# A two-branch decoder trunk on eight cores: tokens between instruction streams, convolution diagonals on GpSimd, and separate buffers in the GLA chunk loop

## The chip, the cores and the metric

The kernel runs on all 8 NeuronCores of one Trainium2 chip, one batch element of 4096 tokens on each core. The cores exchange nothing. The metric is the time of the slowest core for the whole call, in microseconds (us). Engines are named as the profile names them: PE is TensorE, DVE is VectorE, ACT is ScalarE, POOL is GpSimd, SP is SyncE, which here only issues transfers.

## The reference: what is computed

Two layers run one after the other on a residual stream h of width 1024. Each layer does:

```
u = RMSNorm(h);  proj = u @ w_in            # 1024 -> 8224: z, xBC, dt, q, k, v, g, a_lr, merge gates
xBC = silu(causal_conv4(xBC));  x, B, C = split(xBC)
y_ssd = group_rmsnorm((ssd_chunked(x, dt, B, C, chunk=128) + d*x) * silu(z))    # 16 heads of 64, state 128
log_a = log_sigmoid(a_lr @ w2 + b) / 16
y_gla = rmsnorm(gla_chunked(q, k, v, log_a)) * silu(g)                          # 4 heads, key 128, value 256
h = h + W_out( sigmoid(g0) * (y_ssd @ Wb0) + sigmoid(g1) * (y_gla @ Wb1) )
```

Both branches carry a state from chunk to chunk. After the second layer the output is RMSNorm(h) for the real tokens (16 meta tokens precede them).

## The kernel before, in words

Tokens are cut into chunks of 128. The 33 chunks of a core form 11 tiles of three chunks (N = 384 tokens), and the function `tile_layer(ti, l)` runs 22 times: 11 tiles by 2 layers. Weights are read once in float32 through the POOL queue during tile 0, cast to bf16 on the way, and stored to a scratch tensor; from tile 1 on, SP loads them from there, in groups of 1024 x 512, into three slots. `next_w` issues the load of the group two ahead.

Every instruction is recorded by `A(engine, fn, reads, writes)`. Dependencies come from the keys in `reads` and `writes`. A dependency on an earlier instruction of the same engine also becomes a wait, except on PE. Each engine executes its own instructions strictly in the order in which they were committed.

The parts of a layer, in order:

- A: for each chunk c: sum of squares of h (ACT, L679, into a scratch `sqj`), power -0.5 (POOL, L683), scaling into `ub` (DVE, L686), eight transposes (PE, L690), copy to `uT` (DVE, L692).
- B and C: the small projections, then the 16 blocks of xBC (PE L734, ACT evacuation L736). POOL copies the convolution's history (L740, L741).
- E, the convolution: it is done on PE, with diagonal matrices as one operand. `gen_diag(blk)` writes four diagonals of 128x128 for a block, one for each tap (DVE, L748), into a ring `DG` of four blocks. Three times a group of four blocks gets its diagonals and is then used; the matmuls over token-major output are L757 and L760, those over channel-major output L779 and L782. Each result goes through tanh on ACT (L666) and a DVE product (L667).
- P2: two recorded streams are merged. Stream H holds the SSD recurrence for chunks 0, 1, 2. For each chunk it makes `At` (DVE L841), cumulated decays (PE L847, ACT L850), masks and products (DVE L857, L859), the three POOL products `xdt`, `xw`, `xd` (L864 to L868), the output matmuls, squares (ACT L900), power (POOL L904), `yn` (DVE L908, ACT L911), transposes (PE L916), and the state update, whose first part is POOL L922 into `stmp`. Stream F holds the projections z, q, k, v, g (PE L793 to L823).
- P3: two more streams. Stream I holds the GLA recurrence. Before the change it first makes the gate exponents of all three chunks (PE L979 to L983, ACT Exp L985, ACT Ln L989, PE L994, a copy to `x2` L996), and then, chunk by chunk, the exponentials `eg` and `emg` (L1001, L1002), which are the two halves of `stmp`, the products `qtl`, `ktl` (DVE L1004, L1006), scores (PE L1011), outputs (L1029, L1031), squares (ACT L1033), power (POOL L1036), `on` (L1039, the same buffer as `yn`), transposes (L1045), and the state update (PE L1055, DVE L1058 into `stmp`, ACT L1061 to `Gbf`, POOL L1064 to `Sgla`). Stream J is `merge_branch(0)`: gates (PE L946, ACT tanh L948) and branch projection (PE L954, DVE L957).
- P4 and OUT: `merge_branch(1)`, then the output projection (PE L1077) added to h (DVE L1079).
- After the second layer of a tile: final norm (L1100 to L1105) into the one buffer `onorm`, and the store by SP (L1109); SP then loads the next tile's x into h (L1092).

How two streams are merged is the planner's part. A stream is cut into steps by `STEP()`. `merge` repeatedly takes the first step of a stream whose estimated stall is below 0.25, and otherwise the one with the smallest stall. The stall of a step is the sum, over its instructions, of how far each has to wait beyond the moment at which its engine is free in the planner's account:

```
stall += (t - t0) * (1.0 if eng == "pe" else 0.35)
```

So a POOL or SP that has been free for long counts as stall when a step at last uses it. The account uses `est_dur`, for example 0.3 + 0.0016 per element for a POOL product and 0.22 + 0.0009 per element for ACT. The order is fixed at build time. `GIVE(token)` and `NEED(token)` hold a step back until another stream has given the token; `NEED` also ends the current step.

## Time and profile before

| | |
|---|---|
| time before, median of 2 runs | 7409.49 us (7268.45 and 7550.54) |
| profiled execution, its own time | 7146.18 us |
| profiled execution, span of core 0 | 7144.7 us |
| spans of the eight cores | 7127.3 to 7144.7 us |
| mean granted PE clock | 0.766 to 0.768 of 2.4 GHz |
| busy share of the span | PE 63%, DVE 38%, ACT 30%, POOL 15% |

The profiled execution spends 1.5 us outside the span. No engine is busy all the time: the shares are averages over stages with different limits, and what bounds the kernel is found stage by stage. One layer pass takes some 310 us away from tile borders.

### The profile page before, as it was taken

To read this page: it belongs to the slowest core of one execution; us is meant where nothing else is said; L and a number is where in the kernel's file an instruction comes from. 1 tells how busy PE (TensorE), PEld (TensorE's weight loads), DVE (VectorE), ACT (ScalarE), POOL (GpSimd) and SP (SyncE) were. 2 spreads that over 40 slices of the span, in tenths; PEclk is the share of its full clock that TensorE was granted. 3 is DMA by queue.
4 is the path that set the end of the run, shared out by engine and by line. 5 is a ranking of instruction groups with operands and counts; after the bars stand their busy time and mean duration, and the time that the engine had idled before them with its cause. 6 is when DMAs were issued, how large, how long until landed. Compare 5 with 4: busy or idle time off the path is not lost.

```text
span 7144.7 us, 89000 instructions; the slowest of 8 cores (7127.3 to 7144.7 us)
## 1 busy us (share of the span) xinstructions
PE 4505.0 (63%) x28094; PEld 2808.9 (39%) x28094; DVE 2747.7 (38%) x5686; ACT 2128.9 (30%) x4751; POOL 1050.1 (15%) x1054
## 2 busy tenths in 40 slices
PE   4666756566575756666585656667575656656575
PEld 3333434344343434343343434334343434434343
DVE  3333334343433434243433434243334434343333
ACT  1313223232323323332323323232323323232322
POOL 2212021111111111111102111111102111111111
PEclk8777877777787877777787777778787777778787
DMA  6666412212121212212121211212131222212131
GB/s 109 124 134 127 130 59 83 83 66 83 53 107 65 101 65 83 83 54 95 54 107 59 107 60 71 101 54 80 63 113 65 83 77 71 83 53 98 63 112 51
DMA packets 132247, 594.14 MB, mean 83 GB/s; under 512 B 15784, under 2 KB 61488, under 8 KB 69840
## 3 DMA queue, kind: packets, MB, share of 16 engines
q1 hardware_dynamic: 81632, 542.03, 20.6%
q0 software_dynamic: 50160, 46.41, 5.2%
q8 instruction: 240, 3.93, 0.2%
q14 instruction: 215, 1.76, 0.1%
HBM read 571.89 MB, written 62.91 MB: 89 GB/s over the span
## 4 chain that ended last, share of the span: by engine, by line
PE 55%; DVE 19%; issue 10%; ACT 6%; DMA 5%; POOL 4%; DVEq 1%; SPq 0%; ACTq 0%; POOLq 0%
PE pb L734 6%; PE pb L954 6%; PE pb L946 6%; PE pb L847 5%; DVE s_dg L748 4%; PE pb L1077 3%; PE pb L804 3%; PE pb L760 3%; PE pb L813 3%; PE pb L823 3%; PE pb L793 3%; DVE s_yn L908 2%; PE pb L782 2%; DMA s_wb<-w_in 2%; ACT s_sqj L1033 2%
## 5 line engine op out<-in xcount | busy, mean ns | idle before, releaser
L760 PE MATMUL pb<-s_dg,s_xbcT 128*128 128x128 bf16 x3168 | 391.5, 288 | 335.6 <-DVE s_dg L748 335.6
L666 ACT ACTIVATE s_th<-pb 128x512 bf16<-128x512 f32 (+1 forms) x506 | 283.4, 560 | 823.4 <-PE pb L760 464.5
L734 PE MATMUL pb<-s_uT,s_wb 128*128 128x384 bf16 x2816 | 497.1, 342 | 39.6 <-DMA s_wb<-w_in 39.6
L946 PE MATMUL pb<-s_uT,s_wb 128*128 128x384 bf16 x2816 | 481.8, 330 | 43.9 <-DMA s_wb<-w_in 31.6
L954 PE MATMUL pb<-s_xbcT,s_wb 128*128 128x384 bf16 x2816 | 500.1, 338 | 12.9 <-DMA s_wb<-w_br 12.9
L847 PE MATMUL pb<-s_tri,s_At 128*128 128x128 f32 x2112 | 369.4, 349 | 184.4 <-DVE s_At L841 184.4
L760 PEld LDWEIGHTS pb<-s_dg,s_xbcT 128*128 128x128 bf16 x3168 | 307.3, 132 | 391.0 <-issue 391.0
L847 PEld LDWEIGHTS pb<-s_tri,s_At 128*128 128x128 f32 x2112 | 348.5, 259 | 222.6 <-issue 222.5
L748 DVE TENSOR_SCALAR s_dg<-s_identb,s_cw 128x128 bf16<-128x128 bf16 x1408 | 377.6, 284 | 115.0 <-DVE s_dg L748 2.3
L916 PE MATMUL pt<-s_identb,s_yn 128*128 128x128 bf16 x528 | 66.8, 306 | 553.6 <-ACT s_yn L911 553.6
L904 POOL TENSOR_TENSOR s_r<-s_r,s_mhalf 128x4 f32<-128x4 f32 x66 | 67.0, 1014 | 2173.4 <-DVE s_r L903 2173.4
L734 PEld LDWEIGHTS pb<-s_uT,s_wb 128*128 128x128 bf16 x2816 | 284.6, 102 | 257.7 <-issue 92.5
L946 PEld LDWEIGHTS pb<-s_uT,s_wb 128*128 128x128 bf16 x2816 | 277.9, 99 | 240.7 <-issue 64.5
L954 PEld LDWEIGHTS pb<-s_xbcT,s_wb 128*128 128x128 bf16 x2816 | 285.6, 102 | 215.1 <-issue 44.3
L948 ACT ACTIVATE s_gth<-pb 128x384 bf16<-128x384 f32 x352 | 170.5, 491 | 540.8 <-PE pb L946 540.5
L841 DVE TENSOR_SCALAR s_At<-s_strict,s_da_t 128x128 f32<-128x128 f32 x1056 | 309.9, 352 | 29.2 <-PE pb L847 8.5
L690 PE MATMUL pt<-s_identb,s_ub 128*128 128x128 bf16 x528 | 64.2, 298 | 399.5 <-DVE s_ub L686 399.5
L830 DVE SCALAR_TENSOR_TENSOR s_sgT<-s_th,s_gw 128x384 bf16<-128x384 bf16 x176 | 98.2, 558 | 552.4 <-ACT s_th L829 551.2
L1077 PE MATMUL pb<-s_wb,s_qkT 128*128 128x512 bf16 x1056 | 243.3, 392 | 61.3 <-POOL s_qkT L963 45.6
L736 ACT ACTIVATE s_xbcT<-pb 128x384 bf16<-128x384 f32 x352 | 172.9, 491 | 362.7 <-PE pb L734 362.7
L916 PEld LDWEIGHTS pt<-s_identb,s_yn 128*128 128x128 bf16 x528 | 51.4, 138 | 579.6 <-issue 579.6
L961 DVE SCALAR_TENSOR_TENSOR s_t1m<-s_gth,pb 128x384 f32<-128x384 bf16 x176 | 97.6, 554 | 423.3 <-PE pb L954 417.6
(174 smaller groups left out, 8361.3 us busy)
## 6 DMA issues: line engine op xcount, KB each, us to landing
s_wb<-wscr SPq DMA_DIRECT2D x440, 1024.0 KB, 4.8
wscr<-s_wb SPq DMA_DIRECT2D x44, 1024.0 KB, 8.5
s_wb<-w_in POOLq DMA_DIRECT2D x32, 1024.0 KB, 18.7
s_h<-x SPq DMA_DIRECT2D x32, 512.0 KB, 5.4
out<-s_onorm SPq DMA_DIRECT2D x32, 512.0 KB, 2.6
s_wb<-w_br POOLq DMA_DIRECT2D x8, 1024.0 KB, 17.2
s_wb<-w_out POOLq DMA_DIRECT2D x4, 1024.0 KB, 17.0
s_fnw_bc<-fnw SPq DMA_DIRECT2D x1, 512.0 KB
```

The costliest lines, as they stand in the source:

```text
L666: A("act", lambda e: e.activation(out=th[:, 0:ncols], in_=bank_ap, func=AF.Tanh, scale=0.5), reads=[key], writes=[tkey])
L734: A("pe", lambda e, k=k, j=j, wb=wb, bank=bank: e.matmul(bank[:, 0:N], lhsT=wb[:, k, j * 128:(j + 1) * 128], rhs=uT[:, k, :], start=(k == ...
L748: A("dve", lambda e, dg=dg, tap=tap, col=col: e.tensor_scalar(out=dg[:, tap, :], in0=identb[:], scalar1=cw[:, col:col + 1], scalar2=None, ...
L760: A("pe", lambda e, o=o, blk=blk, tap=tap, dg=dg, c=c: e.matmul(o, lhsT=xbcT[:, blk, c * 128 + 1 + tap:c * 128 + 1 + tap + 128], rhs=dg[:, ...
L793: A("pe", lambda e, k=k, c=c, wb=wb, bank=bank: e.matmul(bank[:, :], lhsT=uT[:, k, c * 128:(c + 1) * 128], rhs=wb[:, k, :], start=(k == 0) ...
L804: A("pe", lambda e, k=k, j=j, wb=wb, bank=bank: e.matmul(bank[:, 0:N], lhsT=wb[:, k, j * 128:(j + 1) * 128], rhs=uT[:, k, :], start=(k == ...
L813: A("pe", lambda e, k=k, c=c, wb=wb, bank=bank: e.matmul(bank[:, :], lhsT=uT[:, k, c * 128:(c + 1) * 128], rhs=wb[:, k, :], start=(k == 0) ...
L841: A("dve", lambda e, hh=hh, hd=hd, c=c: e.tensor_scalar(out=At[:, hh, :], in0=strict[:], scalar1=da_t[:, c, hd:hd + 1], scalar2=None, op0= ...
L847: A("pe", lambda e, bank=bank, hq=hq, hh=hh: e.matmul(bank[:, hq * 128:(hq + 1) * 128], lhsT=At[:, hh, :], rhs=tri[:], start=True, stop=True),
L946: A("pe", lambda e, k=k, jj=jj, wg=wg, bank=bank: e.matmul(bank[:, 0:N], lhsT=wg[:, k, jj * 128:(jj + 1) * 128], rhs=uT[:, k, :], start=(k ...
L954: A("pe", lambda e, k=k, jj=jj, wbr=wbr, bank=bank: e.matmul(bank[:, 0:N], lhsT=wbr[:, k, jj * 128:(jj + 1) * 128], rhs=xbcT[:, b * 8 + k, ...
L1077: A("pe", lambda e, k=k, c=c, wo=wo, bank=bank: e.matmul(bank[:, :], lhsT=qkT[:, k, c * 128:(c + 1) * 128], rhs=wo[:, k, :], start=(k == 0 ...
```

## The change

- `gen_diag` runs on POOL instead of DVE, as a two-operation `tensor_scalar`.
- In part A the scaling into `ub` runs on ACT instead of DVE. The squares that went to the scratch `sqj` now go to buffers that are written later anyway: `ub` in part A and in the final norm, `yn` in stream H, `on` in stream I. `sqj` is gone.
- Stream I makes the gate exponents chunk by chunk, directly ahead of their use. `eg` and `emg` read PSUM directly; the copy to `x2` is gone. `e1`, `eg`, `emg` and `on` are buffers of their own. `Sgla` is updated in place, without `stmp`, and has one key for each half.
- The set `given` is kept from the first merge to the second, and stream F, H, I and J carry more tokens ("q", "k", ("v", c), "g", "Fdone", "ysT").
- The two halves of the PSUM ring change places between the streams. `gth` is one buffer for both branches.
- The final norm is written in place into h and stored from there, with one semaphore for each chunk; `onorm` is gone.
- The planner's estimate for a POOL `tensor_scalar` is 0.1 + 0.0015 per element. `MARK` and the logs issue nothing.

```
-                    A("dve", lambda e, ...: e.tensor_scalar(out=dg[:, tap, :], in0=identb[:], scalar1=cw[:, col:col + 1], scalar2=None, op0=ALU.mult),
+                    A("pool", lambda e, ...: e.tensor_scalar(out=dg[:, tap, :], in0=identb[:], scalar1=cw[:, col:col + 1], scalar2=0.0, op0=ALU.mult, op1=ALU.add),
                       reads=["identb", "cw"], writes=[dkey])
...
-                A("act", ...: e.activation(out=sqj[:], in_=h[:, c, :], func=AF.Square, accum_out=ssq[:, c:c + 1]), ...)
+                ub, ukey = UB.get()
+                A("act", ...: e.activation(out=ub[:], in_=h[:, c, :], func=AF.Square, accum_out=ssq[:, c:c + 1]), ...)
...
-                A("dve", ...: e.tensor_scalar(out=ub[:], in0=h[:, c, :], scalar1=rs[:, c:c + 1], scalar2=None, op0=ALU.mult),
+                A("act", ...: e.activation(out=ub[:], in_=h[:, c, :], func=AF.Copy, scale=rs[:, c:c + 1]),
...
-                A("act", ...: e.activation(out=e1c, in_=bank[:, :], func=AF.Exp, scale=-1.0), reads=[key], writes=[ek])
+                A("act", ...: e.activation(out=e1[:], in_=bank[:, :], func=AF.Exp, scale=-1.0), reads=[key], writes=["e1"])
+                A("act", ...: e.activation(out=e1[:], in_=e1[:], func=AF.Ln, bias=1.0), reads=["e1"], writes=["e1"])
                 STEP()
-            for c in range(NCH):
-                e1c, ek = ebufs[c]
-                A("act", ...: e.activation(out=e1c, in_=e1c, func=AF.Ln, bias=1.0), reads=[ek], writes=[ek])
...
-                A("act", ...: e.activation(out=x2[:, c, :].bitcast(F32), in_=bankg[:, :], func=AF.Copy), reads=[keyg], writes=[("x2", c)])
...
+                A("act", ...: e.activation(out=eg[:], in_=bankg[:, :], func=AF.Exp, bias=QS_LN), reads=[keyg], writes=["eg"])
+                A("act", ...: e.activation(out=emg[:], in_=bankg[:, :], func=AF.Exp, scale=-1.0), reads=[keyg], writes=["emg"])
+                A("act", ...: e.activation(out=egl[:, :], in_=bankg[...], func=AF.Exp), reads=[keyg], writes=["egl"])
+                NEED("q")
+                NEED("k")
...
-                    A("dve", ...: e.tensor_tensor(out=stmp[:, hs], in0=Sgla[l][:, hs], in1=bank[:, :], op=ALU.add), ...)
+                    A("dve", ...: e.tensor_tensor(out=Sgla[l][:, hs], in0=Sgla[l][:, hs], in1=bank[:, :], op=ALU.add), ...)
...
-            merge([sI, sJ])
+            merge([sI, sJ], given)
...
-                ob, okey = ON.get()
-                A("dve", ...: e.scalar_tensor_tensor(out=ob[:], in0=h[:, c, :], scalar=rs[:, c:c + 1], in1=fnw_bc[:], ...), ...)
+                A("dve", ...: e.scalar_tensor_tensor(out=h[:, c, :], in0=h[:, c, :], scalar=rs[:, c:c + 1], in1=fnw_bc[:], ...), ...)
...
-                A("sp", ...: e.dma_start(out=out_d[r0:r0 + 128, :], in_=ob[:]), reads=[okey], writes=[ok], dma_sem=osem)
+                A("sp", ...: e.dma_start(out=out_d[r0:r0 + 128, :], in_=h[:, c, :]), reads=[("h", c)], writes=[ok], dma_sem=osems[c])
```

## Rows read from the trace of the kernel before

**Rows 1.** Head of the page: span and instructions of the slowest core.

```profile
span 7144.7 us, 89000 instructions; the slowest of 8 cores (7127.3 to 7144.7 us)
```

**Rows 2.** Windows E and P2: length; PE, PEld, DVE, ACT, POOL busy; PEclk; DMA.

```profile
3664.00:3712.00 48.00, 29.28 (x241) 22.38 (x238) 27.78 (x87) 12.08 (x28) 6.15 (x5) 0.72 0.06 23
3712.00:3822.00 110.00, 68.24 (x433) 43.71 (x434) 56.16 (x103) 36.21 (x80) 19.97 (x12) 0.80 0.21 77
```

**Rows 3.** Timeline of E: start us, duration us, engine, line, shapes, count, idle before.

```profile
3665.46 0.27 POOL L741 COPY s_hist<-s_xbcT 128x48 bf16<-128x48 bf16 x1
3666.97 5.07 DVE L748 TENSOR_SCALAR s_dg<-s_identb,s_cw 128x128 bf16<-128x128 bf16 x16
...
3674.81 0.63 PE L760 MATMUL pb<-s_dg,s_xbcT 128*128 128x128 bf16 x4
...
3688.46 7.06 DVE L748 TENSOR_SCALAR s_dg<-s_identb,s_cw 128x128 bf16<-128x128 bf16 x16
3689.10 1.90 POOL L868 TENSOR_TENSOR s_xd<-s_x,s_dskh_bc 128x1024 bf16<-128x1024 bf16 x1
...
3699.98 0.81 PE L782 MATMUL pb<-s_xbcT,s_dg 128*128 128x384 bf16 x4
...
3704.40 5.07 DVE L748 TENSOR_SCALAR s_dg<-s_identb,s_cw 128x128 bf16<-128x128 bf16 x16
...
3712.10 3.27 DVE L841 TENSOR_SCALAR s_At<-s_strict,s_da_t 128x128 f32<-128x128 f32 x16
```

**Rows 4.** POOL by line and form: count, busy us, mean ns, idle before with releasers.

```profile
L1064 POOL TENSOR_SCALAR s_Sgla<-s_stmp,s_egl 128x256 f32<-128x256 f32 x264 | 128.3, 486 | 357.3 <-ACT s_Gbf L1061 206.5 <-DVE s_stmp L1058 117.3 <-POOL s_Sgla L1064 33.4
...
L741 POOL COPY s_hist<-s_xbcT 128x48 bf16<-128x48 bf16 x22 | 5.3, 240 | 2.8
...
L568 POOL COPY s_selN<-s_sel 128x384 bf16<-128x384 bf16 x3 | 1.6, 529 | 8.0 <-DMA s_wmisc<-w_in 7.8
```

**Rows 5.** Timeline of P2 at the end of chunk 0: POOL and DVE together.

```profile
3763.20 1.02 POOL L904 TENSOR_TENSOR s_r<-s_r,s_mhalf 128x4 f32<-128x4 f32 x1 [72.20 <-DVE s_r L903]
3764.18 1.90 POOL L922 TENSOR_TENSOR s_stmp<-s_Sssd,s_cdb 128x1024 f32<-128x1024 f32 x1
3764.33 3.81 DVE L908 TENSOR_SCALAR s_yn<-s_t,s_r 128x256 bf16<-128x256 f32 x2 [1.27 <-POOL s_r L904]
```

**Rows 6.** DVE and ACT by line and form: part A, and a scaled copy.

```profile
L679 ACT ACTIVATE s_sqj<-s_h 128x1024 bf16<-128x1024 f32 x66 | 69.7, 1057 | 350.5 <-DMA s_h<-x 141.8 <-DVE s_h L1079 139.1 <-DVE s_rs L681 26.1
...
L911 ACT ACTIVATE s_yn<-s_t,s_r 128x256 bf16<-128x256 f32 x132 | 64.1, 504 | 307.1 <-DVE s_yn L908 307.1
...
L686 DVE TENSOR_SCALAR s_ub<-s_h,s_rs 128x1024 bf16<-128x1024 f32 x66 | 49.7, 753 | 55.3 <-POOL s_rs L683 55.3
```

**Rows 7.** Timeline of P3, the GLA chain.

```profile
3825.55 1.07 ACT L985 ACTIVATE s_t<-pb 128x512 f32<-128x512 f32 x2
...
3831.88 1.28 ACT L989 ACT_TABLE_LOAD   x1
...
3835.81 1.06 PE L994 MATMUL pb<-s_tri,s_stmp 128*128 128x128 f32 x8
...
3839.73 0.58 PE L1011 MATMUL pb<-s_qtl,s_ktl 128*128 128x128 bf16 x4 [2.86 <-DVE s_ktl L1006]
...
3851.03 2.37 ACT L1061 ACTIVATE s_Gbf<-s_stmp,s_egl 128x256 bf16<-128x256 f32 x4 [5.59 <-DVE s_stmp L1058]
...
3855.97 0.59 PE L1011 MATMUL pb<-s_qtl,s_ktl 128*128 128x128 bf16 x4 [5.63 <-DVE s_ktl L1006]
...
3882.84 3.40 PE L954 MATMUL pb<-s_xbcT,s_wb 128*128 128x384 bf16 x10
```

**Rows 8.** Chain that ended last, at a border between tiles.

```profile
3300.44 2.60 DMA out<-s_onorm
...
3309.45 4.46 DMA s_h<-x
```

**Rows 9.** Timeline of POOL in tile 0: weight loads by its queue.

```profile
108.78 0.87 POOL L640 DMA_DIRECT2D s_wb<-w_in  x1 [5.73 <-DMA wscr<-s_wb]
```

More of the change, by code:

```diff
@@ L297, in est_dur, with MARK @@
             return 0.5
-        SIM = {"free": {e: 0.0 for e in Sched.ENGS}}
+        SIM = {"free": {e: 0.0 for e in Sched.ENGS}, "pebusy": 0.0, "log": [], "dbg": dbg, "mlog": []}
+        def MARK(name):
+            SIM["log"].append((name, max(SIM["free"].values()), SIM["free"]["pe"], SIM["pebusy"]))
         def _lat(d, eng):
@@ L372, in step_stall, with merge @@
             return stall
-        def merge(streams):
+        def merge(streams, given):
             segs = []
@@ L466, in build @@
         stmp = sb("stmp", [128, D])
-        e1 = t1[:, 0:512]
-        l1 = t1[:, 512:1024]
-        eg = stmp[:, 0:512]
-        emg = stmp[:, 512:1024]
-        on = yn
+        e1 = sb("e1", [128, 512])
+        eg = sb("eg", [128, 512])
+        emg = sb("emg", [128, 512])
+        on = sb("on", [128, D], BF16)
         qtl = sb("qtl", [128, 4, 128], BF16)
@@ L475, in build @@
         attm = sb("attm", [128, 4, 128], BF16)
-        gth = [sb("gth%d" % i, [128, 4, N], BF16) for i in range(2)]
+        gth0 = sb("gth0", [128, 4, N], BF16)
+        gth = [gth0, gth0]
         t0m = sb("t0m", [128, 8, N], BF16)
@@ L671, in build @@
         out_keys = []
-        osem = S.new_sem("osem")
+        osems = [S.new_sem("osem%d" % i) for i in range(NCH)]
         xsems = [S.new_sem("xsem%d" % i) for i in range(NCH)]
@@ L834, in tile_layer @@
             REC[0] = sH
-            PB.ring = PBb
+            PB.ring = PBh
             for c in range(NCH):
@@ L937, in tile_layer @@
             PB.ring = PBfull
-            merge([sH, sF])
+            given = set()
+            merge([sH, sF], given)
+            MARK("P3")
             def merge_branch(b):
@@ L947, in merge_branch @@
                               reads=uT_all + [wgkey], writes=[key])
-                        A("act", lambda e, bank=bank, jj=jj: e.activation(out=gth[b][:, jj, :], in_=bank[:, 0:N], func=AF.Tanh, scale=0.5), reads=[key], writes=[("gth", b, jj)])
+                        A("act", lambda e, bank=bank, jj=jj: e.activation(out=gth[b][:, jj, :], in_=bank[:, 0:N], func=AF.Tanh, scale=0.5), reads=[key], writes=[("gth", jj)])
                         STEP()
                     wbr, wbkey = next_w((l, "br", (b, j)))
+                    if b == 0:
+                        NEED("ysT")
                     for jj in range(4):
@@ L957, in merge_branch @@
                             A("dve", lambda e, bank=bank, jj=jj, j=j: e.scalar_tensor_tensor(out=t0m[:, j * 4 + jj, :], in0=gth[0][:, jj, :], scalar=1.0, in1=bank[:, 0:N], op0=ALU.add, op1=ALU.mult),
-                              reads=[key, ("gth", 0, jj)], writes=[("t0m", j * 4 + jj)])
+                              reads=[key, ("gth", jj)], writes=[("t0m", j * 4 + jj)])
                         else:
@@ L968, in tile_layer @@
             REC[0] = sJ
-            PB.ring = PBa
+            PB.ring = PBf
+            NEED("Fdone")
             merge_branch(0)
@@ L990, in tile_layer @@
-            for c in range(NCH):
-                e1c, ek = ebufs[c]
                 bankg, keyg = PB.get()
                 for j in range(4):
-                    A("pe", lambda e, bankg=bankg, j=j, e1c=e1c: e.matmul(bankg[:, j * 128:(j + 1) * 128], lhsT=e1c[:, j * 128:(j + 1) * 128], rhs=tri16[:], start=True, stop=True),
-                      reads=[ek, "tri16"], writes=[keyg])
-                A("act", lambda e, bankg=bankg, c=c: e.activation(out=x2[:, c, :].bitcast(F32), in_=bankg[:, :], func=AF.Copy), reads=[keyg], writes=[("x2", c)])
@@ new lines, in tile_layer @@
+                A("act", lambda e, bankg=bankg: e.activation(out=eg[:], in_=bankg[:, :], func=AF.Exp, bias=QS_LN), reads=[keyg], writes=["eg"])
+                A("act", lambda e, bankg=bankg: e.activation(out=emg[:], in_=bankg[:, :], func=AF.Exp, scale=-1.0), reads=[keyg], writes=["emg"])
+                A("act", lambda e, bankg=bankg: e.activation(out=egl[:, :], in_=bankg[:, :].rearrange("p (j t) -> p j t", j=4)[:, :, 127], func=AF.Exp), reads=[keyg], writes=["egl"])
+                NEED("q")
@@ new lines, in tile_layer @@
+                NEED("k")
+                A("dve", lambda e, cs=cs: e.tensor_tensor(out=qtl[:], in0=qkT[:, 0:4, cs], in1=eg[:].rearrange("p (j t) -> p j t", j=4), op=ALU.mult),
+                  reads=["eg"] + [("qkT", j) for j in range(4)], writes=["qtl"])
+                A("dve", lambda e, cs=cs: e.tensor_tensor(out=ktl[:], in0=qkT[:, 4:8, cs], in1=emg[:].rearrange("p (j t) -> p j t", j=4), op=ALU.mult),
+                  reads=["emg"] + [("qkT", 4 + j) for j in range(4)], writes=["ktl"])
@@ L1022, in tile_layer @@
                 obk = []
+                NEED(("v", c))
                 for hb in range(2):
@@ L1040, in tile_layer @@
                                                                           in1=bc(r4g[:, hb * 2:(hb + 1) * 2].unsqueeze(2), [128, 2, 256]), op=ALU.mult),
-                      reads=[key, "r4g"], writes=[("yn", hb)])
+                      reads=[key, "r4g"], writes=[("on", hb)])
                 STEP()
+                NEED("g")
                 bank, key = PT.get()
```

98 lines of the change are left out of this document (54 added, 44 removed).

## The prediction

> **What bounds the kernel now.** The page gives the span [rows 1], and its busy shares say that no engine fills it, so I went on to the windows of one layer pass. In E, which takes 48 us, PE is busy for 29, DVE for 28 and POOL for 6; in P2, 110 us, PE for 68 and DVE for 56 [rows 2]. Neither stage is at the limit of an engine: both are chains of hand-overs. The timeline of E then shows how DVE and PE alternate. DVE writes 16 diagonals in 5.07 us, PE uses them, DVE's products follow, and only then come the next 16: the batches start at 3666.97 and, two later, at 3688.46 [rows 3]. The reader is to see that a batch costs its own length in full, because the ring holds exactly one batch. In P3 the timeline shows one chain through ACT, DVE, PE and POOL, 16.2 us from chunk to chunk (3839.73 to 3855.97), while stream J's matmuls wait until 3882.84 [rows 7]. The chain at a tile border runs through the store of one result before the next is computed, then through the load of x [rows 8]. So an edit counts by what it does to these chains.
>
> **E: the diagonals on POOL.** What an instruction will take no row shows. POOL's two-operation form takes 0.486 us for 256 elements, a plain copy 0.240 for 48 and 0.529 for 384 [rows 4], which puts a copy of 128 at 0.31. The diagonal has 128 elements: 0.31 to 0.486, and I take 0.36, which is 0.31 plus most of the 0.06 by which the two-operation form exceeds a copy at 256. The four taps of a block write one key, so each waits for the one before; such a wait is 33.4 / 198 = 0.17 us on POOL [rows 4]. A batch is then 16 x 0.36 + 12 x 0.17 = 7.8 us, against 5.07.
>
> Against that, POOL is not behind DVE's products. It can begin at 3665.75, as its history copy ends, 1.2 us before DVE did. It can begin the next batch when the first block has had its last use, 3675.44, which is 3.4 us after the batch's end at 3672.04 [rows 3]. So batches start at 3665.75, 3677.05 and 3688.35, and the third ends at 3696.15. Its first block is free 5.3 us after the end of the batch (3700.79 against 3695.52), so the fourth runs from 3701.5 to 3709.3. Before, the first `At` came 2.63 us after the last diagonal (3709.47, 3712.10); now it would come at 3711.9. Net: -0.2 us, and 0.64 us for each 10 ns of the price: -3.4 at 0.31, +7.9 at 0.486. The Trainium skill (GPSIMD Engine Reference, 3.1 Elementwise — side-by-side cycle accounting) gives one-input work on GpSimd 1.03 cycles an element; by that and the 0.486 the diagonal is an estimated 0.376, and this term +0.8 instead of -0.2.
>
> **P2: what is queued behind the diagonals.** POOL executes in order, so `xdt`, `xw` and `xd` of chunk 0, which ran hidden within E (the last at 3689.10, 1.90 us [rows 3]), now come behind the last diagonal: 5.7 us, of which 3.07 lie after the moment at which DVE is ready for `At`. Their reader is PE, later, and that costs nothing. But DVE suffers beside POOL: two `yn` of 256 elements take 3.81 us next to `stmp` [rows 5], and the third batch of diagonals took 7.06 instead of 5.07 next to `xd` [rows 3]. A DVE instruction slips in between two of POOL's. So `At` loses 3.07 less two instructions of 0.2 (3.27 / 16): +2.6 us, between 0 and 3.1. Nothing covers it: PE goes from `At` through the whole of F without a gap. The Trainium skill (SBUF — State Buffer, Who interferes with whom) calls the port pair of VectorE and GpSimd an exclusive lock, held for a whole instruction; rows 3 and 5 agree, and by the lock alone the term would be its upper bound. It speaks against moving work to POOL as such.
>
> **A: the scaling on ACT.** DVE takes 0.753; ACT takes 1.057 for a plain 1024 and 0.504 for a scaled 256 [rows 6], so I take 1.15 for a scaled 1024. It stands in the chain of each chunk: 3 x 0.4 = +1.2 us. ACT's next square now waits behind it, and is done while PE transposes and DVE copies. Between +0.9 and +1.8.
>
> **P3: exponents chunk by chunk.** For chunk 0 two of three Exp and Ln go ahead of nothing any more. Its Exp is done at 3826.2; table load and Ln (1.28 + 0.6) end at 3828.1; by the planner's rule two gates of J slip in before the exponentials, with their tanh, and tanh takes a table load back (1.28 + 1.0); then two exponentials and the two products, 2.3 us. The scores come at about 3832.7 instead of 3839.73 [rows 7]: -7.0. For chunks 1 and 2 the preparation is now inside the chain. From the end of `Gbf` (3853.40) to the scores it was 2.57 us, with `emg` waiting for `stmp`; now it is Exp 0.6, load 1.28, Ln 0.6, PE 1.06, two exponentials 1.15, a product 0.7 and some 0.75 of hand-overs, 6.15 us: +3.6, and +2.3 for chunk 2, whose table is still there [rows 7]. The sum is -1.1 us, between -3 and +3. In the Trainium skill (ScalarE: Activation LUTs, What ACT_TABLE_LOAD costs) a switch costs about 2.66 us with its drain; the next instruction here starts at once after 1.28, so I keep 1.28. By the page this term would be an estimated 2 x 1.38 = 2.8 us higher, for the two loads that the chain gains.
>
> **The tokens.** Every new token is given in the first merge, so when the second begins nothing is held back by one. What is left of them is that `NEED` cuts steps. The swap of PSUM halves, one `gth`, squares into `ub`, `yn` and `on`, and `Sgla` in place have one answer: the buffers' last readers are many us back, so nothing, and when a reader is late, under 0.5 us.
>
> **Tile border.** The second and third results waited for the store before them, 2.60 us each from issue to landing, and x was loaded at 3309.45 [rows 8]. In place, the products follow each other at 2.2 us (power and hand-overs between), the last ends at 3304.8, and the load is issued near 3305.6. Its new wait, for the store of chunk 0, ended at 3303.04. -3.8 us, 11 times: -42, give or take 10.
>
> **Tile 0.** Its weights come through POOL's queue. The load issued at 108.78 [rows 9], during E, moves behind the 64 diagonals, in both layers. It is needed only some 10 us into P2: 0 to 40 us, near the low end; I take +6 twice, +12.
>
> **The sum.** For 22 passes: E -4, `At` +57, A +26, P3 -24; tile borders -42, tile 0 +12: +25 us on 7146.18, or 7171 (+0.35%). The two timed runs lie 1.7% and 5.7% above the profiled execution, their median at 7409.49; the same ratio gives 7435.
>
> **Rivals.**
> 1. POOL's diagonal is dear. At 0.486 E costs +7.9 instead of -0.2, 22 x 8.1 = 178 us more: 7349, +2.8%, or about 7620 on the median. From 0.45 us on it is over 2%. For it: the fixed part of POOL's instructions is large (0.240 for 48 elements). Against: the copies [rows 4]. With other costs of this sign (loads, late POOL) 22 in 100.
> 2. The planner's order in P2 turns. Chunk 0's power on POOL found POOL idle for 72 us [rows 5]; in the planner's account idle time x 0.35 is stall, and so all of F was taken first, and chunks 1 and 2 run with PE mostly idle. With the diagonals on POOL that idle time shrinks. When F's q blocks come up, some 20 us into P2, POOL has been idle for 42 us before (since 3691.0), stall 14.7, and now for 18, stall 6.3; with 2.7 for the other engines it is 9, while a step of F costs 4 to 6 (its own waits, and 0.35 of SP's idle time when it has a load). F still wins, by some 3. If it did not, F would fill gaps of chunks 1 and 2, at an estimated 20 us a pass: 6770, -5.3%. 7 in 100.
> 3. J enters the gaps of I. With `NEED` the weight load becomes a step of its own, yet it carries some 60 us of SP's idle time x 0.35 = 21, and I's steps mostly under 12. If it were taken, 96 matmuls, some 16 us, would be hidden: -330 us, 6840. 3 in 100.
> 4. POOL is cheap (0.31) and `At` slips through: -70 - 57 against my sum, 7044, -1.4%. 12 in 100, within 2%.
>
> **Chances and range.** A measurement tells about 2% from no change. My case, with its terms' bounds, 56; with rival 4, and the parts of rival 1 that stay below 2%, the middle holds 66. Faster by over 2%: 12 (rivals 2 and 3, and a cheap POOL together with a good P3). Slower: 22. The terms' bounds, not all on one side at once, give -75 to +140 us about. The low end stands on the level of the profiled execution, 7080, the high end on that of the slower run of before, 7550.54 plus some 100: 7650.
>
> **What would show it.** Right: L748's line on POOL at 0.34 to 0.38; E as long as before; the first `At` slowed at the start of P2, with `xdt` to `xd` beside them; scores of chunk 0 some 7 us earlier in P3 and chunk periods near 20 and 18.5 instead of 16.2; two more table loads a pass; J's matmuls still after the last L1055; x loaded 4 us earlier. Wrong: matmuls of L804 to L823 between chunks 1 and 2 of H, or L954 within I (then 2 or 3); a diagonal of 0.45 or more (then 1).

## The result, and the profile after

| | before | after |
|---|---|---|
| median of the runs, us | 7345.17 (10 runs) | 7435.01 (11 runs) |
| ratio of undisturbed runs | 1 | 1.0158 (95% interval 1.0126 to 1.0190) |
| profiled execution, own time / span of core 0 | 7146.18 / 7144.7 us | 7285.52 / 7283.0 us |
| mean granted PE clock, core 0 | 0.768 | 0.753 |

The changed kernel is 1.6% slower, which is within the 2%, and the median of its runs is the forecast of 7435 us. The sum behind the forecast was less good: it had +25 us against the profiled execution, and the slowest core of that execution shows +139. This part looks for the other 114 us. Some 25 of them belong to core 0 alone, since the mean of the eight cores is only 113 us above the kernel before. In some runs the cores of a die show a lower clock and a longer time than in the others: "undisturbed" is said of cores without this, over all runs on record their median is 7145 us before and 7250 us after, and in a profile with such a die I read a core of the other one.

The head of the page after, as in [rows 1], with the busy times of the engines and, by slices, the granted clock:

```profile
span 7283.0 us, 89204 instructions; the slowest of 8 cores (7226.1 to 7283.0 us)
## 1 busy us (share of the span) xinstructions
PE 4636.7 (64%) x28094; PEld 2910.8 (40%) x28094; DVE 2387.2 (33%) x4212; ACT 2222.0 (31%) x4795; POOL 1568.1 (22%) x2462
...
PEclk8777777677777867777787767777787867777787
```

E and the first us of P2, the timeline that answers to [rows 3]. The first three rows are POOL's history copy and first two diagonals; the next two are the starts of the second and the fourth batch, and the others the meeting at `At` (now L859) and the first projection matmul (now L804):

```profile
3741.81 0.23 POOL L750 COPY s_hist<-s_xbcT 128x48 bf16<-128x48 bf16 x1
3742.01 0.38 POOL L758 TENSOR_SCALAR s_dg<-s_identb,s_cw 128x128 bf16<-128x128 bf16 x1
3742.55 0.38 POOL L758 TENSOR_SCALAR s_dg<-s_identb,s_cw 128x128 bf16<-128x128 bf16 x1 [0.17 <-POOL s_dg L758]
...
3753.51 0.38 POOL L758 TENSOR_SCALAR s_dg<-s_identb,s_cw 128x128 bf16<-128x128 bf16 x1 [3.57 <-PE pb L770]
...
3779.36 0.38 POOL L758 TENSOR_SCALAR s_dg<-s_identb,s_cw 128x128 bf16<-128x128 bf16 x1 [6.46 <-PE pb L792]
...
3789.09 1.90 POOL L884 TENSOR_TENSOR s_xw<-s_x,s_wq 128x1024 bf16<-128x1024 bf16 x1
3790.20 4.50 DVE L859 TENSOR_SCALAR s_At<-s_strict,s_da_t 128x128 f32<-128x128 f32 x11
3790.95 1.91 POOL L886 TENSOR_TENSOR s_xd<-s_x,s_dskh_bc 128x1024 bf16<-128x1024 bf16 x1
3791.22 0.46 PE L865 MATMUL pb<-s_tri,s_At 128*128 128x128 f32 x2 [2.37 <-DVE s_At L859]
3793.08 6.52 PE L865 MATMUL pb<-s_tri,s_At 128*128 128x128 f32 x30 [1.40 <-DVE s_At L859]
3794.88 1.93 DVE L859 TENSOR_SCALAR s_At<-s_strict,s_da_t 128x128 f32<-128x128 f32 x5 [0.19 <-PE pb L865]
3799.66 1.67 PE L804 MATMUL pb<-s_wb,s_uT 128*128 128x512 bf16 x7
```

Three things are to be seen. A diagonal takes 0.38 us, and the next starts 0.54 us after it, since it waits 0.17 for the one before. The 16 `At` take 6.6 us (3790.20 to 3796.81) instead of 3.27. And the matmuls on them take 0.22 us each (6.52 / 30), against 0.12 in the kernel before, whose row is:

```profile
3712.63 3.81 PE L847 MATMUL pb<-s_tri,s_At 128*128 128x128 f32 x32 [1.81 <-DVE s_At L841]
```

The windows view of the two stretches of these matmuls (length; PE, PEld, DVE, ACT, POOL busy; PEclk; DMA) says why. First after, then before:

```profile
3793.00:3799.60 6.60, 6.52 (x33) 6.54 (x34) 3.13 (x14) 1.79 (x3) 0.00 (x0) 0.53 0.00 0
```

```profile
3714.00:3716.50 2.50, 2.50 (x27) 2.49 (x26) 1.37 (x7) 1.65 (x3) 0.00 (x0) 1.00 0.00 0
```

PE is granted 0.53, nearly all of it at its lower level, 1.2 GHz, where it had 2.4 GHz before. It had waited 2.37 and then 1.40 us for `At`; whether this is why its clock fell, these rows do not show.

How much of the stretch is POOL's doing? The view by source, for the first two `At` (duration in ns: shortest, median, longest):

```profile
L859 DVE TENSOR_SCALAR s_At<-s_strict,s_da_t x2: 878/1408/1937, 3790.2 to 3791.0; 128x128 f32<-128x128 f32 x2
```

The first takes 0.88 us and ends at 3791.08, as `xw` ends (3790.99); the second takes 1.94 and ends at 3792.94, as `xd` ends (3792.86). The other 14 take 0.27 to 0.29, as in the kernel before, but the last five start 0.43 us apart instead of 0.20: `At` has eight buffers, and each comes free with two matmuls of 0.22 us. In all 20 passes of tiles 1 to 10 just two `At` are held in this way. The time that they lose is 2.0 to 2.9 us, 2.35 on average. The stretch from the first `At` to the first projection matmul is 4.65 us longer, so the other 2.3 us go with the slower matmuls.

The same in sums over the whole kernel, lines by form, of after:

```profile
L758 POOL TENSOR_SCALAR s_dg<-s_identb,s_cw 128x128 bf16<-128x128 bf16 x1408 | 521.5, 375 | 470.8 <-POOL s_dg L758 171.7 <-PE pb L770 156.9 <-PE pb L792 142.2
...
L859 DVE TENSOR_SCALAR s_At<-s_strict,s_da_t 128x128 f32<-128x128 f32 x1056 | 373.0, 404 | 43.7 <-PE pb L865 16.1 <-DVE s_At L859 0.7
```

P3, beside [rows 7]. The timeline after, chunk 0 and the start of chunk 1:

```profile
3911.41 0.58 ACT L1009 ACTIVATE s_e<-pb 128x512 f32<-128x512 f32 x1
3912.07 1.28 ACT L1010 ACT_TABLE_LOAD   x1
3913.36 0.63 ACT L1010 ACTIVATE s_e<-s_e 128x512 f32<-128x512 f32 x1
3914.01 1.28 ACT L971 ACT_TABLE_LOAD   x1
...
3914.61 1.05 PE L1014 MATMUL pb<-s_tri,s_e 128*128 128x128 f32 x8
...
3918.59 0.38 PE L1028 MATMUL pb<-s_qtl,s_ktl 128*128 128x128 bf16 x4 [1.19 <-DVE s_ktl L1023]
...
3932.09 1.28 ACT L1010 ACT_TABLE_LOAD   x1
...
3934.27 2.04 PE L1014 MATMUL pb<-s_tri,s_e 128*128 128x128 f32 x8 [4.45 <-ACT s_e L1010]
...
3938.62 0.58 PE L1028 MATMUL pb<-s_qtl,s_ktl 128*128 128x128 bf16 x4 [2.31 <-DVE s_ktl L1023]
```

The first matmuls on the exponents are L1014, the scores L1028. The scores of chunk 0 come 7.2 us after the first Exp (14.2 before), and the next 20.0 us later (16.2 before). The eight matmuls of L1014 take 1.05 us in chunk 0, right behind J's gate matmuls, and 2.04 in chunk 1, after 4.45 us of waiting.

The border between tiles, SP's queue after (start, duration of the issuing, count), beside [rows 8]:

```profile
3370.83 4.71 SPq L1130 DMA_DIRECT2D out<-s_h  x3
3375.94 3.12 SPq L1113 DMA_DIRECT2D s_h<-x  x3
```

The last product in h ends at 3375.12, and x is issued 0.8 us later, without a store between. From the first to the third of these products it is 4.3 or 4.4 us at each of the ten borders, where it was 8.1 to 8.3 us before.

From the timelines of both kernels I took the first instruction of each stage in all 22 passes, and summed the differences (after less before). On core 0 this splits the 138.3 us of the span, up to 2.9 us that part A of tile 0 starts earlier. The last column has the same sums as a mean of the eight cores:

| stretch | forecast | measured, core 0 | a pass, tiles 1 to 10 | mean of the cores |
|---|---|---|---|---|
| A | +26 | +22.0 | +1.2 | +25.2 |
| E, from the first evacuation of C to the first `At` | -4 | +23.1 | +1.1 | +11.6 |
| first `At` to the first matmul of F | +57 and tile 0's +12 | +110.5 | +4.7 | +102.2 |
| rest of P2 | 0 | +8.2 | +0.4 | -1.4 |
| P3: scores of chunk 0 / 1 / 2 | -154 / +79 / +51 | -148.9 / +87.0 / +69.7 | -7.0 / +3.8 / +3.3 | -148.8 / +86.6 / +70.3 |
| end of P3, P4, OUT, borders | -42 | -30.4 | -3.7 at a border, +0.8 elsewhere | -34.5 |

### The profile page after: what moved, and what is told of

Read it like the earlier page. It is cut to its first block, busy times and chain, and to the rows that moved or that the text cites. A ratio compares the mean times of both kernels' runs of the same rounds, so it can differ in the third digit from the quotient of the medians.

```text
span 7283.0 us, 89204 instructions; the slowest of 8 cores (7226.1 to 7283.0 us)
## 1 busy us (share of the span) xinstructions
PE 4636.7 (64%) x28094; PEld 2910.8 (40%) x28094; DVE 2387.2 (33%) x4212; ACT 2222.0 (31%) x4795; POOL 1568.1 (22%) x2462
## 4 chain that ended last, share of the span: by engine, by line
PE 51%; DVE 13%; issue 11%; POOL 11%; ACT 9%; DMA 4%; POOLq 0%; DVEq 0%; ACTq 0%; SPq 0%
POOL s_dg L758 7%; PE pb L743 6%; PE pb L979 6%; PE pb L865 5%; PE pb L969 5%; PE pb L1098 3%; PE pb L815 3%; PE pb L826 3%; PE pb L838 3%; PE pb L770 3%; PE pb L804 3%; DVE s_At L859 2%; DVE s_yn L926 2%; DMA s_wb<-w_in 2%; ACT s_on L1051 2%
## 5 line engine op out<-in xcount | busy, mean ns | idle before, releaser
L758 POOL TENSOR_SCALAR s_dg<-s_identb,s_cw 128x128 bf16<-128x128 bf16 x1408 | 521.5, 375 | 470.8 <-POOL s_dg L758 171.7
L865 PE MATMUL pb<-s_tri,s_At 128*128 128x128 f32 x2112 | 426.5, 385 | 230.6 <-DVE s_At L859 230.6
L969 PE MATMUL pb<-s_uT,s_wb 128*128 128x384 bf16 x2816 | 508.2, 341 | 41.9 <-DMA s_wb<-w_in 26.4
L743 PE MATMUL pb<-s_uT,s_wb 128*128 128x384 bf16 x2816 | 493.6, 340 | 38.4 <-DMA s_wb<-w_in 38.4
L979 PE MATMUL pb<-s_xbcT,s_wb 128*128 128x384 bf16 x2816 | 507.5, 342 | 14.9 <-DMA s_wb<-w_br 14.9
L865 PEld LDWEIGHTS pb<-s_tri,s_At 128*128 128x128 f32 x2112 | 401.3, 293 | 278.2 <-issue 278.1
L969 PEld LDWEIGHTS pb<-s_uT,s_wb 128*128 128x128 bf16 x2816 | 285.7, 102 | 257.4 <-issue 94.3
L859 DVE TENSOR_SCALAR s_At<-s_strict,s_da_t 128x128 f32<-128x128 f32 x1056 | 373.0, 404 | 43.7 <-PE pb L865 16.1
L979 PEld LDWEIGHTS pb<-s_xbcT,s_wb 128*128 128x128 bf16 x2816 | 288.4, 103 | 221.5 <-issue 53.7
L988 POOL TENSOR_TENSOR s_qkT<-s_t0m,s_t1m 128x384 bf16<-128x384 bf16 x176 | 161.1, 916 | 569.7 <-DVE s_t1m L986 569.7
## 6 DMA issues: line engine op xcount, KB each, us to landing
s_wb<-w_in POOLq DMA_DIRECT2D x32, 1024.0 KB, 15.8
```

Source lines behind the costliest of these rows:

```text
L743: A("pe", lambda e, k=k, j=j, wb=wb, bank=bank: e.matmul(bank[:, 0:N], lhsT=wb[:, k, j * 128:(j + 1) * 128], rhs=uT[:, k, :], start=(k == ...
L758: A("pool", lambda e, dg=dg, tap=tap, col=col: e.tensor_scalar(out=dg[:, tap, :], in0=identb[:], scalar1=cw[:, col:col + 1], scalar2=0.0, ...
L859: A("dve", lambda e, hh=hh, hd=hd, c=c: e.tensor_scalar(out=At[:, hh, :], in0=strict[:], scalar1=da_t[:, c, hd:hd + 1], scalar2=None, op0= ...
L865: A("pe", lambda e, bank=bank, hq=hq, hh=hh: e.matmul(bank[:, hq * 128:(hq + 1) * 128], lhsT=At[:, hh, :], rhs=tri[:], start=True, stop=True),
L969: A("pe", lambda e, k=k, jj=jj, wg=wg, bank=bank: e.matmul(bank[:, 0:N], lhsT=wg[:, k, jj * 128:(jj + 1) * 128], rhs=uT[:, k, :], start=(k ...
L979: A("pe", lambda e, k=k, jj=jj, wbr=wbr, bank=bank: e.matmul(bank[:, 0:N], lhsT=wbr[:, k, jj * 128:(jj + 1) * 128], rhs=xbcT[:, b * 8 + k, ...
```

## The experiments

Each expectation was written before its run. Spans are those of the profiled execution, slowest core, unless another is named; stretches are means over the passes of tiles 1 to 10, taken as in the table above.

### One part undone, one part alone

Diagonals back on DVE, in the changed kernel (a_diag_dve):

```
-                    A("pool", ... e.tensor_scalar(out=dg[:, tap, :], ..., scalar2=0.0, op0=ALU.mult, op1=ALU.add),
+                    A("dve", ... e.tensor_scalar(out=dg[:, tap, :], ..., scalar2=None, op0=ALU.mult),
```

> The changed kernel with the diagonals alone back on DVE, in the one-operation form. Theory 1 (nearly all of the loss hangs on the diagonals: E 1.1 us and the stretch from the first At to the first projection matmul 4.65 us a pass, some 9 us more in tile 0): span 7283 - 127 - 9 = 7147 us, the stretch back from 9.1 to 4.4 us, and 1.00 to 1.005 of the time of before. Theory 2 (the clock of PE and the other edits carry it: ACT's scaling, the exponents in the chain): at most the 1.1 and 3.2 us of DVE and POOL come back, 7190 us or more, and the cumulated-decay matmuls still run at the lower clock level, 0.21 us each.

Measured: cores 7132 to 7172 us, core 0 at 7159 (7145 before, 7283 after). From its first diagonal to the first `At`, E is as long as before (45.1 us; 48.0 after), the stretch from `At` to F 4.7 us (9.1 after), and part A is still 1.1 us longer. Core 0 is 12 us above the 7147 of theory 1, and its tile 0 is 12 us longer than in the kernel before. Theory 2 falls. In 5 of the 20 passes the stretch is 6.0 us instead of 4.4, with matmuls at the slower pace; in the kernel before it is one pass of 20. So PE's clock falls at this place without POOL too.

The opposite, the same line on POOL in the kernel before (b_diag_pool):

> The kernel before with the diagonals alone on POOL. Theory 1: the same terms with the other sign, 7145 + 127 + 9 = 7281 us, 1.019 of before; the stretch from the first At to the first projection matmul 9.1 us instead of 4.4, with PE granted 0.5 in it. Theory 2: 7240 us or less. If the loss of the change came from what the diagonals meet only in the changed kernel (squares in ub and yn, the other halves of PSUM), 7170.

Measured: 1.0186 of before (0.9969 to 1.0403), which by itself leaves open whether it is slower. The profiled core 0 has 7297 us, but at a clock of 0.748; undisturbed cores of this kernel have 0.76 and a median of 7233 us. The stretch at `At` is 9.0 us, E 1.8 us longer from its own start, which is 1.0 earlier: the places are those of theory 1. Its total is not, since it was built on the +138 us of core 0. In medians of undisturbed cores the whole change costs 105 us (7145 to 7250), this line alone in the kernel before 88 (7233), and taking it back in the changed kernel gives back 95 (7155). So most of the loss is that of this one line; the others nearly cancel, with 10 to 17 us left.

### Why the stretch at At costs 4.7 us

The three POOL products of chunk 0 wait for the last `At`, in the changed kernel (a_hold):

```
                 A("pool", ... (xdt) ...,
-                  reads=[("x2", c), ("dth", c)], writes=["xdt"])
+                  reads=[("x2", c), ("dth", c)] + ([("At", hh) for hh in range(8)] if c == 0 else []), writes=["xdt"])
```

> The changed kernel, with xdt, xw and xd of chunk 0 held on POOL until the last At of the chunk is written. Theory 1 (two losses with one cause: At runs beside POOL and takes 6.4 us instead of 3.3, and the pause and the slow feed let PE fall to its lower clock level): At back to 3.3 us, the matmuls behind it near 0.12 us each, the stretch 9.1 to about 4.5 us, a span of 7283 - 22 x 4.5 = 7184 us. Rival (PE has fallen already in E, where it waits for POOL's diagonals, and stays there whatever At does): At 3.3 us but the 32 matmuls still 0.21 us each, the stretch 7 to 7.5 us, 7240 us.

Measured: 1.0039 of before (0.9989 to 1.0090), span 7210 us, between the two forecasts. The stretch is 4.3 to 4.6 us in 11 of the 20 passes of tiles 1 to 10, and 6.1 to 7.0 in the other nine. One of these, `At` and its matmuls in the timeline:

```profile
3448.93 2.12 DVE L859 TENSOR_SCALAR s_At<-s_strict,s_da_t 128x128 f32<-128x128 f32 x10
3449.46 6.29 PE L865 MATMUL pb<-s_tri,s_At 128*128 128x128 f32 x32 [1.87 <-DVE s_At L859]
```

The first 10 `At` come at 0.21 us each, as before the change, yet the matmuls run at 0.20. So both were partly right: no `At` is held by POOL any more, which had cost 2.35 us a pass, and the clock is a loss of its own, which in nearly half of the passes stays when the first is gone.

### What a batch of diagonals costs

A key for each tap, so that no tap waits for another (a_tapkey):

```
-                      reads=["identb", "cw"], writes=[dkey])
+                      reads=["identb", "cw"], writes=[(dkey, tap)])
```

and the matmuls read `(dkey, tap)`.

> The changed kernel with a key for each tap of a diagonal block, so that the four taps of a block no longer wait for one another on POOL. Theory (a batch of 16 diagonals costs its own length in full, and 12 x 0.17 us of it are these waits): a batch 6.1 us instead of 8.1, E and what follows up to the first At 4 x 2.0 = 8 us shorter in each pass, 22 x 8 = 176 us; and since At then comes no later than before and PE waits less in E, some of the passes keep the high clock level at At, up to 3 us more each: a span of 7283 - 176 = 7107, down to 7050 us. Rival (PE's own work and DVE's products set the length of E; the batches only slide into their shadow): under 3 us a pass, 7220 us or more.

Measured, on the undisturbed die: 6957 to 6983 us, core 4 at 6957, against a forecast of 7050 to 7107. E shrinks from 48.0 to 34.8 us, 13 a pass where I expected 8. Its timeline on core 4, and by source the first `At`:

```profile
3565.60 5.57 POOL L758 TENSOR_SCALAR s_dg<-s_identb,s_cw 128x128 bf16<-128x128 bf16 x16
3574.17 5.57 POOL L758 TENSOR_SCALAR s_dg<-s_identb,s_cw 128x128 bf16<-128x128 bf16 x16 [3.00 <-PE pb L770]
3582.84 5.57 POOL L758 TENSOR_SCALAR s_dg<-s_identb,s_cw 128x128 bf16<-128x128 bf16 x16 [3.09 <-PE pb L770]
3593.28 5.57 POOL L758 TENSOR_SCALAR s_dg<-s_identb,s_cw 128x128 bf16<-128x128 bf16 x16 [4.87 <-PE pb L792]
...
3600.55 8.37 DVE L859 TENSOR_SCALAR s_At<-s_strict,s_da_t 128x128 f32<-128x128 f32 x16
3600.68 1.90 POOL L884 TENSOR_TENSOR s_xw<-s_x,s_wq 128x1024 bf16<-128x1024 bf16 x1
3602.54 1.90 POOL L886 TENSOR_TENSOR s_xd<-s_x,s_dskh_bc 128x1024 bf16<-128x1024 bf16 x1
```

```profile
L859 DVE TENSOR_SCALAR s_At<-s_strict,s_da_t x1: 3961/3961/3961, 3600.6 to 3600.6; 128x128 f32<-128x128 f32 x1
```

Diagonals that do not wait for each other start 0.35 us apart (5.57 / 16), less than the 0.375 that one takes: a batch is 5.57 instead of 7.9, which is 9.5 us for four. I did not isolate the remaining 3.7; a tap's buffer now also comes free with its own last reader. The rival falls. `At` now meets two whole products of POOL: the first one lasts 3.96 us, until `xd` has ended, and none gets in between the two. The 16 take 8.4 us, the stretch 10.4, and the hope for the high clock there was wrong: the matmuls are slow in all 20 passes.

Keys and hold together (a_tap_hold):

> The changed kernel with a key for each tap, and xdt to xd of chunk 0 held until the last At. With the keys alone the first At took 8.4 us beside xw and xd and PE waited 5.5 us for it. Theory (DVE beside POOL's products is the cause; where PE is also fed without pauses in E, its clock stays at the high level): At in 3.3 us in every pass, the stretch from At to the first projection matmul 4.4 us in all passes, 6 us a pass less than with the keys alone: an undisturbed core at 6957 - 22 x 6 = 6825 us. Rival (the low clock level at At is a matter of the fp32 matmuls or of E itself): the stretch 4.4 in some passes and 6 to 7 in others, as with the hold alone; 6870 us.

Measured: cores 6894 to 6925 us. The stretch is 5.3 us on average: 4.3 or 4.4 in 9 of 20 passes and 6.0 in 11. The hold brings 5.1 us a pass at this place, where 6 were expected; but the clock still falls in half of the passes, though PE waits less in E. There the theory fails and the rival holds. Cores 4 to 7 are 61 us faster than with the keys alone, though the place has become 110 us shorter in sum: the rest of P2 and the end of the pass are 43 us longer, for which I have no cause. Two passes in its timeline, with `At` at the same pace and the matmuls at either level:

```profile
2077.28 3.22 DVE L859 TENSOR_SCALAR s_At<-s_strict,s_da_t 128x128 f32<-128x128 f32 x16
2077.71 3.81 PE L865 MATMUL pb<-s_tri,s_At 128*128 128x128 f32 x32 [1.66 <-DVE s_At L859]
...
4221.25 3.56 DVE L859 TENSOR_SCALAR s_At<-s_strict,s_da_t 128x128 f32<-128x128 f32 x16
4221.78 5.44 PE L865 MATMUL pb<-s_tri,s_At 128*128 128x128 f32 x32 [1.76 <-DVE s_At L859]
```

What decides it from pass to pass stays open.

### Part A, the border, and the exponents

The scaling on ACT and the final norm in place, alone, in the kernel before (b_edges):

> The kernel before with two small parts of the change alone: the scaling of part A on ACT, and the final norm in place with one store semaphore for each chunk. Theory (the terms of the prediction, +1.2 us a pass and -3.8 us at a tile border, as they seem to stand in the trace after): 7145 + 26 - 42 = 7129 us, part A 1.1 to 1.3 us longer. Rival (what the trace after shows at these places comes from elsewhere in the change): no difference at either place, 7145 us.

No core of the profiled execution is undisturbed; those of the two other runs have a median of 7133 us, 12 below the 7145 of before, where the two terms ask for 16. At the places, on cores 4 to 7 against the same cores of before: part A +1.3 us a pass, and 4.3 or 4.4 us from the first to the third result at a border instead of 8.1 or more. The whole step from OUT to the next part A is 2.9 us shorter there, and the same step inside a tile 0.6 longer. Both terms stand.

The exponents of the three chunks ahead, in the changed kernel (a_lnbatch):

```
-                A("act", ... out=e1[:], in_=bank[:, :], func=AF.Exp, scale=-1.0), reads=[key], writes=["e1"])
-                A("act", ... out=e1[:], in_=e1[:], func=AF.Ln, bias=1.0), reads=["e1"], writes=["e1"])
+                (Exp of all three chunks, then three Ln, four matmuls and a copy to x2 for each, as before)
```

> The changed kernel, with the exponents of all three chunks made ahead in stream I, as before the change (Exp, Exp, Exp, three Ln, copies to x2), and the rest of the change as it is. Theory (the terms of P3 as the trace shows them: -7.0 for the scores of chunk 0, +3.85 and +3.3 for chunks 1 and 2, which nearly cancel): scores of chunk 0 7 us later, chunk periods back to 16.2 us, the span within 15 us of 7283. Rival (eg, emg and Sgla with buffers of their own shorten the chunks too, and this was hidden by the exponents): chunk periods of 15 us or less and a span of 7250 us or less.

Core 0 has 7265 us at a clock of 0.748. The scores of chunk 0 come 14.4 us after the first Exp, and the chunk periods are 15.9 and 16.0 us, so the rival falls. In P3 cores 0 to 3 are 14 us shorter in sum than in the changed kernel, and 24 us longer as a whole, most of it in the rest of P2, which this edit leaves as it is. The first theory holds within that: in this order of the work no difference of more than some 25 us is shown between exponents ahead and in the chain.

### The planner's account, where the gain is

Prediction and profile both showed PE mostly idle in chunks 1 and 2 of H while all of F was already done, and J behind I. One expression was changed (a_plan, in the changed kernel; b_plan, in the kernel before):

```
-                stall += (t - t0) * (1.0 if eng == "pe" else 0.35)
+                stall += (t - t0) * {"pe": 1.0, "dve": 0.35, "act": 0.35}.get(eng, 0.0)
```

> The changed kernel with one line of the planner changed: idle time of POOL and SP no longer counts as stall (PE 1.0, DVE and ACT 0.35, others 0). The orders become H and F mixed through all three chunks, and J mixed into I. Theory (PE waits in the chains of H and I, and the work of F and J fits into these gaps): from the trace F takes 44 us of PE in chunk 0 where some 25 would do, and J's 96 branch and 24 gate matmuls behind I some 25 us: 30 to 40 us a pass, a span of 6400 to 6650 us. Rival (the chains of H and I go through ACT and DVE, which F and J's evacuations delay, so that the chains grow by what is filled in): 6900 us or more.

Measured: 0.8958 of before (0.8874 to 0.9042), span 6442 us. From `At` to the first Exp of I it is 96 instead of 121 us, from the last matmul of I to OUT 25 instead of 40, and the chains of I are only 2.4 us longer. The rival falls. PE in the middle of P3 of this kernel: J (L969, L979) stands between I's lines, and L1014 shows the clock, 1.13 us where J has just run, 2.05 after 5.77 us of waiting:

```profile
3480.53 4.06 PE L979 MATMUL pb<-s_xbcT,s_wb 128*128 128x384 bf16 x24
3484.43 0.61 PE L1064 MATMUL pt<-s_identb,s_on 128*128 128x128 bf16 x8
...
3487.26 4.06 PE L969 MATMUL pb<-s_uT,s_wb 128*128 128x384 bf16 x24
3492.80 1.13 PE L1014 MATMUL pb<-s_tri,s_e 128*128 128x128 f32 x8 [1.47 <-ACT s_e L1010]
...
3512.79 2.05 PE L1014 MATMUL pb<-s_tri,s_e 128*128 128x128 f32 x8 [5.77 <-ACT s_e L1010]
```

> The kernel before with the same one line of the planner changed (idle time of POOL and SP counts nothing). It tells how much of the gain of that line needs the change. Theory (the mixing of H and F is the same in both, but J can enter I only where the change cut the steps: in the kernel before, the exponents of the three chunks stand ahead, J's 16 steps all fall into the wait behind them, and the chains of chunks 0 to 2 then run with PE empty): P2 shorter by what it is in the changed kernel with that line, and P3 no shorter than before: 7145 - 22 x 20 = 6700 us. Rival (the tokens and the finer steps play no part): as far below its own base as the changed kernel with that line, 7145 - 840 = 6300 us.

Measured: 0.9128 of before (0.9089 to 0.9167), span 6578 us. P2 is as much shorter (`At` to Exp 116 to 91 us). But the scores of chunk 0 come 27 us after the first Exp instead of 14, with all of J ahead of them, so that the rest up to OUT gains only 2.8 us. The theory's 6700 us is missed by 122, the rival's 6300 by more than twice that. So with this planner the changed kernel is 136 us faster than the one before (6442 against 6578), though it still makes its diagonals on POOL in the slow form. Which part of the change gives that, the last run below tells.

### A version that beats both

Planner's line, a key for each tap, and eight blocks in the ring (a_plan_r8):

```
-        NDG = 4
+        NDG = 8
...
-        e1 = sb("e1", [128, 512])
+        e1 = t1[:, 0:512]
...
-        emg = sb("emg", [128, 512])
+        emg = t1[:, 512:1024]
```

> A version meant to beat both: the changed kernel with the planner's line, a key for each tap, and a ring of eight blocks of diagonals instead of four (e1 and emg lie in t1 for the space). The planner's line alone gave a span of 6442 us. Theory (with eight blocks the batches on POOL run beside the use of those before, so that E is bounded by PE with its 29 us and its evacuations, and xdt to xd of chunk 0 are done before At): E of 48 us falls to 34 to 38, the stretch at At back to 4.4: 15 us a pass, 6442 - 330 = 6110 us. Rival (POOL needs 64 x 0.375 = 24 us of E anyway and slows DVE beside it): 6 us a pass, 6300 us.

Measured: span 5969 us; its two undisturbed runs (5970.34 and 5976.10) are 0.828 of the two of before beside them (7209.81 and 7211.84). E is 31 us instead of 48, less than the 34 to 38 expected. Its timeline, and the windows of E and P2:

```profile
3363.06 22.22 POOL L758 TENSOR_SCALAR s_dg<-s_identb,s_cw 128x128 bf16<-128x128 bf16 x64
3385.25 1.90 POOL L882 TENSOR_TENSOR s_xdt<-s_x,s_dth 128x1024 bf16<-128x1024 bf16 x1
...
3390.36 3.53 DVE L859 TENSOR_SCALAR s_At<-s_strict,s_da_t 128x128 f32<-128x128 f32 x16
3391.20 3.81 PE L865 MATMUL pb<-s_tri,s_At 128*128 128x128 f32 x32 [2.18 <-DVE s_At L859]
```

```profile
3362.50:3390.40 27.90, 24.15 (x231) 17.65 (x230) 11.63 (x24) 11.52 (x27) 27.77 (x69) 0.88 0.12 39
3390.40:3482.00 91.60, 69.43 (x441) 42.50 (x442) 56.26 (x104) 36.86 (x82) 20.42 (x13) 0.89 0.24 81
```

POOL makes all 64 diagonals without a pause, the products of chunk 0 are nearly through before `At`, `At` is back at 3.5 us and its matmuls, in 17 of the 20 passes, at 0.12. PE is granted 0.88 in E, where it had 0.72 before the change.

The same with the diagonals on DVE (a_plan_dve8), and the same with the exponents ahead (a_plan_ln8):

> The same version (5969 us) with the diagonals on DVE instead of POOL. Theory (with eight blocks POOL's 22 us of diagonals run beside PE and cost nothing, while on DVE the 18 us stand in one queue with the 11 us of products that PE's banks wait for): E 2 to 6 us a pass longer, 6010 to 6100 us; so moving them to POOL was right once the ring was large enough, and wrong with four blocks. Rival (a price of 0.28 against 0.35 us decides here too): E the same or shorter, 5970 us or less.

> The version with the planner's line, a key for each tap and eight blocks (5969 us), with the exponents of all three chunks made ahead as before the change. Theory (why the same planner line gave 39 us a pass in the changed kernel and 27 in the one before: with the exponents ahead, the long wait for them draws all of J's steps in, the scores of chunk 0 come 20 us later, and the chains of the chunks then run over an empty PE): scores of chunk 0 at 27 instead of 7 us behind the first Exp, chunk periods near 15 us, 11 to 13 us a pass more, 6210 to 6255 us. Rival (the gain came from the cut at NEED, not from the exponents): within 40 us of 5969.

Diagonals on DVE: 0.8528 of before (0.8431 to 0.8625), 6088 to 6148 us; from its first diagonal to `At`, E is 37 us instead of 31, and cores 0 to 3 are 148 us longer on average. So POOL is the right place with eight blocks, free taps and the changed planner, and cost some 90 us with four blocks, chained taps and the old one. What each of these three does alone for the choice of the engine was not run. Exponents ahead: on the undisturbed die 6154 to 6183 us, chunk periods 15.8 and 15.9 and scores 27 us behind the first Exp; 218 us more than with them in the chain, a little less than the forecast. So with the changed planner it is the exponents in the chain that pay, and the rival, the cut at `NEED`, falls.

## Why the prediction was right, and where its sum was not

The bounds and most of the picture held; that the median came out at the forecast to the us was luck. PE's waits for diagonals and the alternation of batches are in the trace after as worked out, and none of the four rivals came. The diagonal was priced at 0.36 and took 0.375, so POOL was neither dear nor cheap; F still stands wholly in chunk 0, and J's projection behind the last state update.

By the steps of the prediction:

- **E.** Batches were to start 11.3, 11.3 and 13.15 us apart; they do so 11.5, 11.5 and 14.3 apart. The price of 0.375 instead of 0.36 accounts for 1.0 us a pass of the missing 1.3. By the rate that the Trainium skill (GPSIMD Engine Reference, 3.1 Elementwise — side-by-side cycle accounting) gives for one-input work, the diagonal was an estimated 0.376, and the trace agrees. The term was mis-sized: -4 forecast, +23 measured on core 0, +12 as a mean of the cores.
- **`At` beside POOL.** This is the term that failed, +57 and tile 0's +12 against +110.5. Its own mechanism was right: `At` was to lose 2.6 us to POOL's products, between 0 and 3.1, and loses 2.35, because one `At` does get its turn between `xw` and `xd`. The Trainium skill (SBUF — State Buffer, Who interferes with whom) calls the port pair an exclusive lock, held for a whole instruction. The trace agrees: the two `At` that are held end within 0.1 us of POOL's products, and with the hold none is held. The missing piece is PE's clock: the matmuls behind `At` were taken at the 0.12 us of before, and run at up to 0.22. That is the other 2.3 us a pass.
- **Tile 0.** The load did move, from [rows 9] to 154.41, but PE is idle for no load there. The planner takes nine steps of H before F instead of five, so the stretch is 9.4 and 7.9 us longer, 4.7 of which every pass has. The size was near by luck, the reason was another.
- **A.** +1.2 a pass forecast, +1.2 measured; the scaled copy takes 1.148 us where I took 1.15.
- **P3.** -7.0 for chunk 0 and +3.6 for chunk 1 are right to some 0.2 us. For chunk 2 it is +3.3 and not +2.3: its table is still there, but L1014 takes 2.04 us at the lower clock, not the 1.06 of [rows 7], in every pass. It does so in chunk 1 too, where the same us was made up elsewhere. The sum of P3 is +8 instead of -24. The table load of 1.28 us was followed at once by its instruction, as in the rows of before. The Trainium skill (ScalarE: Activation LUTs, What ACT_TABLE_LOAD costs) gives about 2.66 us for a switch: 1.28 for the load, which the trace bears out, and a drain, which it does not show.
- **Borders.** -3.8 forecast, and the two distances between the three results shrink by 3.8 us together. The whole step from OUT to the next part A is 3.3 us shorter on core 0. The rest of this line, +12 against the forecast, is half there, and half in the same step inside a tile, which is 0.6 us longer; I have no cause for it.
- **The total.** The forecast multiplied its sum of +0.35% by the factor of the two timed runs then known, to 7409.49 us for the kernel before. Over ten runs that median is 7345.17, 64 us lower, and the change costs 1.2% in medians and 1.6% in undisturbed runs. The two errors cancel.

Two terms share one error. Every matmul was priced by a row of before, which fixes the clock as well as the work. Behind a new wait the same matmuls took up to nearly twice that, at `At` and in L1014. That the wait is what lowers the clock is not shown: with the hold, PE waits for `At` as little as before the change, and the matmuls are slow in 9 of 20 passes.
